# Attention scores with each head's queries padded by zeros to 128 rows, and the key mask added on VectorE

## The chip, the cores and the metric

One Trainium2 chip, all 8 cores. Each core computes 1024 of the 8192 tokens (half of one of four sequences). The metric is the device time in microseconds of the slowest core. TensorE multiplies, VectorE and ScalarE work on SBUF and PSUM, GpSimd (POOL) starts the weight transfers and sets memory, SyncE (SP) starts the other transfers.

## The reference

One layer of a streaming encoder: modulated normalisation, a token mixer of two head groups side by side, and a SwiGLU channel mixer. What matters here is the attention group: 16 heads of 64, where a chunk of 64 queries sees its own chunk and the 8 before, with a bias by relative position, and keys before the start of the sequence are masked out.

```python
k_pad = jnp.pad(k, ((0, 0), (pad, 0), (0, 0), (0, 0)))
def one_chunk(args):
    n, qc = args
    kb = lax.dynamic_slice_in_dim(k_pad, n * CHUNK, BAND, axis=1)
    vb = lax.dynamic_slice_in_dim(v_pad, n * CHUNK, BAND, axis=1)
    s = jnp.einsum('bthd,bjhd->bhtj', qc, kb).astype(jnp.float32) * scale + bias
    valid = band_pos >= (N_PAST_CHUNKS - n) * CHUNK
    s = jnp.where(valid, s, -jnp.inf)
    p = jax.nn.softmax(s, axis=-1).astype(vb.dtype)
    return jnp.einsum('bhtj,bjhd->bthd', p, vb)
```

Around it stand `h = layernorm(x) * (1 + scale1) + shift1`, `x = layernorm(ALPHA * x + gate1 * mix)`, and the same with the channel mixer.

## The kernel before

Each core holds 16 tiles of 128 tokens: tiles 0 to 7 are history, 8 to 15 its own. On a core with the first half of a sequence the history is zeros, and the input `valid` is 0 for it and 1 elsewhere. The program is one list of instructions for each engine, written out by hand, with semaphores between the engines (`Sig`: `inc` on an instruction, `at` the count to wait for).

Order of the work: modulation vectors from `w_ada` (the weights come by GpSimd's transfers, cast to bf16 on the way), normalisation and transposes, the recurrence over the history, then projections K, V and Q of attention group 0, the attention stage, the recurrence over the own tiles, the output projection, the channel mixer.

The attention stage has 4 groups `ga` of 4 heads and, in each, 8 query tiles T = 8 to 15. The heads of a group are two pairs. Keys lie in `kT` and queries in `qT` with the 64 features of a pair's first head on partitions 0 to 63 and those of the second on 64 to 127. A query tile sees 640 keys, tiles T-4 to T. Of these, the first (12 - T) x 128 belong to the history for T below 12 and may be invalid. `par = ga % 2` selects one of two sets of buffers; group ga + 1 is projected while group ga is attended.

One step (ga, T) on TensorE is: a piece of projection, P·V of the tile before (pair 1), another piece, `scores` of pair 1, `p_tr` of pair 0 (ten transposes of the exponentials, L956), a piece, `p_v` of pair 0 (L977), a piece, `scores` of pair 0 of the next tile, `p_tr` of pair 1, and `o_tr`. The pieces are units K, Q (L774: products of 512 columns), V (L778: 256 columns) and, in group 3, J (512 columns); half a unit `A` of the modulation (L730) stands ahead of some blocks.

`scores` writes the 2 x 640 scores of a pair into the three PSUM banks of `S3`. Its four products (L940) go over 64 rows each, and since the second bank holds the end of the first head and the start of the second, the fourth product waits (L937) for the first two. Where keys may be invalid, a product with `one_r` (one row of ones in each half) and `mrow` (0 or 30000 for each key) adds the mask in the same bank (L942). Queries are scaled by -0.125, so scores are negated and the mask is positive.

On VectorE `add_max` (L1940) subtracts the bias table into `sS` and takes the minimum of each head (L1945); ScalarE makes the exponentials (`p_exp`, into `Pb`), copies the transposed ones out of PSUM (`p_out`, into `PTb`), and shares the evacuation of the projections with VectorE (`proj`, L1445 and L1857 for Q). `sS` is a single buffer: the next add waits for the exponentials. GpSimd's queue starts all weight transfers in the order of `pool_prog`, each behind a wait for the unit that frees its buffer.

Of the kernel before, what the change touches and what calls it, by code (L numbers as in the profile page):

```python
# [20 lines left out]
KB = 1024  # L21
# [116 lines left out]
def emit_program(table):  # L138
# [97 lines left out]
    mrow = const("mrow", [128, 512], BF16)  # L236
    big_r = const("big_r", [128, 128], F32)
    one_r = const("one_r", [128, 128], BF16)
# [25 lines left out]
    qT = [sb("qT%d" % i, ATT[i] + 12 * KB, [128, 2, 1024], BF16) for i in range(2)]  # L264
# [160 lines left out]
    def pool_prog(g):  # L425
        p_const.inc(g.memset(epst[:], EPS), "eps")
        p_const.inc(g.memset(onec[:], 1.0), "one")
        p_const.inc(g.memset(big_r[:], NEG), "big")
        p_const.inc(g.memset(one_r[:], 0.0), "row0")
        g.wait_ge(p_const.h, p_const.at("row0"))  # L430
        p_const.inc(g.memset(one_r[0:1, :], 1.0), "rowa")
        p_const.inc(g.memset(one_r[64:65, :], 1.0), "row")
# [266 lines left out]
    def pe_prog(pe):  # L699
# [209 lines left out]
        def scores(ga, T, pair):  # L909
# [20 lines left out]
            invalid = (12 - T) * 128  # L930


            for hd, lo, hi in ((0, 512, 640), (1, 384, 640), (0, 0, 512), (1, 0, 384)):
                rows = slice(hd * 64, (hd + 1) * 64)
                q = qT[par][rows, pr, off:off + 128]
                if hd == 1 and lo == 0:
                    pe.wait_ge(pe_s.h, pe_s.at("shared", ga, T, pair))  # L937
                o_ = S3[:, hd * 640 + lo:hd * 640 + hi]
                m = min(max(invalid - lo, 0), hi - lo)
                mm = pe.matmul(o_, q, kT[par][rows, pr, off + lo:off + hi], start=True, stop=m == 0)  # L940
                if m > 0:
                    mm = pe.matmul(o_[:, 0:m], one_r[rows, :], mrow[rows, off + lo:off + lo + m], start=False, stop=True)  # L942
                if lo == 512:
                    pe_s.inc(mm, "shared", ga, T, pair)
# [41 lines left out]
        once(v_const, "mrow")  # L986
        once(p_const, "row")
# [309 lines left out]
    def act_prog(a):  # L1297
# [21 lines left out]
        a.wait_ge(p_const.h, p_const.at("row"))  # L1319
# [117 lines left out]
        def proj(kind, ga, *arg):  # L1437
            par = ga % 2
            bank = unit(kind, ga, *arg)
            if kind == "K":  # L1440
                tg, pr = arg
                ins = act(kT[par][:, pr, (tg - 1) * 512:tg * 512], bank, AF.Copy)
            elif kind == "Q":
                tq, pr = arg
                ins = act(qT[par][:, pr, tq * 512:(tq + 1) * 512], bank, AF.Copy, scale=-0.125)  # L1445
            elif kind == "V":
                ins = act(vt[par][:, arg[0] - 4, :], bank[:, 0:256], AF.Copy)
            else:
                ins = act(isb[:, ga - 8, 0:512], bank, AF.Copy)
            a_ev.inc(ins, kind, ga, *arg)  # L1450
# [300 lines left out]
    def dve_prog(v):  # L1751
# [28 lines left out]
        v.wait_ge(p_const.h, p_const.at("row"))  # L1780
        for i in range(4):
            ins = v.tensor_scalar(out=mrow[:, i * 128:(i + 1) * 128], in0=big_r[:], scalar1=valid[:, 4 + i:5 + i], scalar2=-NEG, op0=ALU.mult, op1=ALU.add)
        v_const.inc(ins, "mrow")
# [63 lines left out]
        def proj(kind, ga, *arg):  # L1847
# [80 lines left out]
        def add_max(ga, T, pair):  # L1928
# [487 lines left out]
```

## Time and profile before

| | us |
|---|---|
| median of 3 runs | 1992.34 |
| lowest of them | 1991.97 |
| the profiled execution | 1996.48 |
| its span, slowest core | 1994.9 |
| spans of the eight cores | 1990.5 to 1994.9 |

The profile is of the slowest core of one execution. A row of the timeline gives the start, the time from the first start to the last end, the engine, the line, what is written and read, the shapes and the count; rows of one line that follow each other are merged. The end of a product is the end of its latency, so products overlap in the records; the distance from start to start is the time that TensorE spends. PEld is the loading of weights into TensorE. Brackets give idle time of the engine ahead of the row and what ended it. In the chain of waits the pieces lie end to end.

### The profile page before, as it was taken

Reading aid. Unit: us, or ns where it says so; the run is one execution under the profiler, and the core shown is the slowest. Engines: PE = TensorE matmul, PEld = TensorE weight load, DVE = VectorE, ACT = ScalarE, POOL = GpSimd, SP = SyncE. Lnnn points to the kernel's source line nnn. Section 1 sums busy time; section 2 is a strip of 40 time slices with the busy share of each in tenths; the row PEclk is TensorE's granted clock in tenths of the full one; section 3 lists DMA queues with packets and bytes.
Section 4 is the critical chain, followed back from the end, with each engine's and each line's share of the span. In section 5 each row is a group of like instructions: output and inputs, shape, how many; then the busy total and the mean of one; then the engine's idle time right before and its main releaser. Section 6 shows DMA issues by size and latency. Waiting matters only on the chain.

```text
span 1994.9 us, 33041 instructions; the slowest of 8 cores (1990.5 to 1994.9 us)
## 1 busy us (share of the span) xinstructions
PE 1817.8 (91%) x12356; PEld 972.2 (49%) x12356; DVE 848.3 (43%) x1431; ACT 606.4 (30%) x1264; POOL 170.7 (9%) x330
## 2 busy tenths in 40 slices
PE   0148999999999999998998999999999999999997
PEld 0135666565656556664444444444444444444443
DVE  2035654687888846655698101000000110023068
ACT  2026452466666656663337100000000000000000
POOL 1110000101010011101010110110000001000000
PEclk9999999999999999999998999999999999999999
DMA  9999533475837276648895596665544455785675
GB/s 188 168 199 238 111 69 91 71 116 103 144 75 121 44 115 119 107 84 185 240 175 142 78 150 111 102 111 85 106 68 68 76 85 97 159 165 109 124 195 206
DMA packets 67420, 249.40 MB, mean 125 GB/s; under 512 B 8032, under 2 KB 8512, under 8 KB 61888
## 3 DMA queue, kind: packets, MB, share of 16 engines
q0 software_dynamic: 46080, 167.79, 52.2%
q1 hardware_dynamic: 21184, 79.50, 12.1%
q8 instruction: 102, 1.67, 0.3%
q14 instruction: 54, 0.44, 0.1%
HBM read 391.91 MB, written 23.12 MB: 208 GB/s over the span
## 4 chain that ended last, share of the span: by engine, by line
PE 79%; DMA 10%; DVE 4%; ACT 3%; issue 3%; POOL 0%; DVEq 0%; SPq 0%; ACTq 0%; POOLq 0%
PE pp_S L1240 15%; PE pp_ps L1240 15%; PE pp_ps L778 9%; PE pp_ps L774 9%; PE pp_H L1255 6%; PE pp_S L1255 6%; DMA sb_slot<-w_ada 6%; PE pp_ps L1255 4%; PE pp_S L774 2%; PE pp_H L956 2%; PE pp_S L940 2%; PE pp_S L778 2%; DMA mscr<-sb_modT 1%; DMA sb_x1p<-xs 1%; PE pp_ps L1150 1%
## 5 line engine op out<-in xcount | busy, mean ns | idle before, releaser
L1240 PE MATMUL pp_S<-sb_h2T,sb_half 128*128 128x512 bf16 x1408 | 313.3, 381 | 6.5 <-ACT sb_h2T L1299 6.5
L1240 PE MATMUL pp_ps<-sb_h2T,sb_half 128*128 128x512 bf16 x1408 | 311.0, 379 | 0.0
L774 PE MATMUL pp_ps<-sb_hT,sb_half 128*128 128x512 bf16 x1104 | 255.3, 383 | 7.1 <-DVE sb_hT L1769 5.3
L1240 PEld LDWEIGHTS pp_S<-sb_h2T,sb_half 128*128 128x128 bf16 x1408 | 137.5, 98 | 172.1 <-issue 9.9
L1240 PEld LDWEIGHTS pp_ps<-sb_h2T,sb_half 128*128 128x128 bf16 x1408 | 137.1, 98 | 163.8
L774 PEld LDWEIGHTS pp_ps<-sb_hT,sb_half 128*128 128x128 bf16 x1104 | 104.9, 99 | 122.8 <-issue 12.9
L778 PE MATMUL pp_ps<-sb_half,sb_hT 128*128 128x256 bf16 x1344 | 161.3, 274 | 0.0
L2173 DVE TENSOR_TENSOR sb_actT<-sb_sgb,pp_S 128x512 bf16<-128x512 f32 x44 | 30.2, 686 | 261.5 <-PE pp_S L1240 254.5
L2173 DVE TENSOR_TENSOR sb_actT<-sb_sgb,pp_ps 128x512 bf16<-128x512 f32 x44 | 30.2, 687 | 260.8 <-PE pp_ps L1240 260.8
L778 PEld LDWEIGHTS pp_ps<-sb_half,sb_hT 128*128 128x128 bf16 x1344 | 129.1, 98 | 15.0
L1255 PE MATMUL pp_H<-sb_ringE,sb_actT 128*128 128x512 bf16 x528 | 129.5, 379 | 0.0
L1255 PE MATMUL pp_S<-sb_ringE,sb_actT 128*128 128x512 bf16 x528 | 129.5, 379 | 0.0
L791 PE MATMUL pp_H<-sb_c_act,sb_slot 128*128 128x1 bf16 x512 | 14.8, 165 | 112.8 <-DMA sb_slot<-w_ada 112.8
L1299 ACT ACTIVATE sb_P<-sb_sS,sb_nmx 128x640 bf16<-128x640 f32 x128 | 105.0, 821 | 40.9 <-DVE sb_nmx L1945 40.7
L1940 DVE TENSOR_TENSOR sb_sS<-pp_S,sb_btab 128x1280 f32<-128x1280 f32 x64 | 95.5, 1491 | 32.0 <-PE pp_S L942 17.9
L1299 ACT ACTIVATE sb_sgb<-pp_S 128x512 f32<-128x512 f32 x44 | 26.3, 597 | 266.2 <-PE pp_S L1240 266.2
L1299 ACT ACTIVATE sb_sd<-sb_mv,sb_epst 128x1 f32<-128x1 f32 x24 | 7.0, 291 | 328.6 <-DVE sb_mv L2303 305.7
L1299 ACT ACTIVATE sb_sgb<-pp_ps 128x512 f32<-128x512 f32 x44 | 26.3, 597 | 264.1 <-PE pp_ps L1240 264.1
L1299 ACT ACTIVATE sb_PT<-pp_H 128x1280 bf16<-128x1280 bf16 x64 | 79.2, 1237 | 81.2 <-PE pp_H L956 81.2
L1945 DVE TENSOR_REDUCE sb_nmx<-sb_sS 128x1 f32<-128x640 f32 x128 | 98.9, 814 | 6.9 <-DVE sb_sS L1940 0.5
L1255 PE MATMUL pp_ps<-sb_ringE,sb_actT 128*128 128x512 bf16 x352 | 91.5, 379 | 1.1 <-DVE sb_actT L2173 1.1
L437 POOL DMA_DIRECT2D sb_half<-w_f x88 | 46.7, 548 | 508.2 <-PE pp_ps L1240 467.4
(209 smaller groups left out, 2255.0 us busy)
## 6 DMA issues: line engine op xcount, KB each, us to landing
sb_half<-w_f POOLq DMA_DIRECT2D x88, 512.0 KB, 12.9
sb_slot<-w_ada POOLq DMA_DIRECT2D x64, 512.0 KB, 16.5
sb_half<-w_in POOLq DMA_DIRECT2D x64, 512.0 KB, 14.9
sb_ringE<-w_f POOLq DMA_DIRECT2D x44, 512.0 KB, 9.7
sb_xb<-xs SPq DMA_DIRECT2D x16, 1024.0 KB, 18.2
sb_slot<-w_o POOLq DMA_DIRECT2D x20, 512.0 KB, 20.2
sb_adaR<-w_adam POOLq DMA_DIRECT2D x16, 512.0 KB, 9.5
sb_x1p<-xs SPq DMA_DIRECT2D x8, 1024.0 KB, 13.5
```

The source lines that it names most:

```text
L437: sem.inc(g.dma_start(out=flat[:, i * 2048:(i + 1) * 2048], in_=src[block, i]), *event, by=16)
L774: mm = pe.matmul(bank, w[:, kc, c0:c0 + 128], hT[tg][:, kc, :], start=kc == 0, stop=kc == 15)
L778: mm = pe.matmul(bank[:, 0:wd], hT[T // 4][:, kc, (T % 4) * 128:(T % 4 + 1) * 128], w[:, kc, c0:c0 + wd], start=kc == 0, stop=kc == 15)
L940: mm = pe.matmul(o_, q, kT[par][rows, pr, off + lo:off + hi], start=True, stop=m == 0)
L956: mm = pe.transpose(psP[:, hd, jb * 128:(jb + 1) * 128], Pb[pair][:, hd, jb * 128:(jb + 1) * 128], ident_b[:])
L1150: mm = pe.matmul(ps[b], oT[:, kc, T * 128:(T + 1) * 128], slot16[i][:, kc, :], start=kc == 0, stop=kc == 15)
L1240: mm = pe.matmul(ps[b_ + part], slot8[2 * i + part][:, kc, c0:c0 + 128], h2T[:, kc, th_ * 512:(th_ + 1) * 512], start=kc == 0, stop=kc == 15)
L1255: return pe.matmul(ps[T], actT[kc][:, T * 128:(T + 1) * 128], ringE[(n + 4) % 12][:, kc % 4, :], start=kc == 0, stop=kc == 43)
L1299: return a.activation(out=out, in_=in_, func=func, **kw)
L1940: v_add.inc(v.tensor_tensor(out=sS[:].rearrange("p h u -> p (h u)"), in0=S3[:, 0:1280], in1=btab[ga % 2][:, 2 * pair:2 * pair + 2, :].rear ...
L1945: v_max.inc(v.tensor_reduce(out=nmx[:, T % 2, h:h + 1], in_=sS[:, hd, :], axis=AX.X, op=ALU.min), ga, T, h)
L2173: v_act.inc(v.tensor_tensor(out=actT[j][:, th_ * 512:(th_ + 1) * 512], in0=sgb[n_ % 2][:], in1=ps[2 * ((n_ + 1) % 2) + 1], op=ALU.mult), j ...
```

## The change

Queries are kept in four buffers `qz[par][head]` of 128 partitions instead of two `qT[par]`: the head's 64 rows hold its queries, the other 64 hold zeros, which GpSimd writes once. Every score product then goes over all 128 rows of `kT`; the other head's keys meet zeros. The order is head 0 (512 and 128 columns), head 1 (384 and 256), without the wait for the shared bank. The mask products and their tiles `mrow`, `one_r`, `big_r` are dropped; a column `mcol` (0 or 30000, one value on all partitions) is added to the first (12 - T) x 128 scores of each head on VectorE, in one instruction with the bias, and the other columns take the bias as before. Each evacuation of Q becomes two, one for each head. The zeros of the second buffer set are written once the last normalised tile is through, as one of these buffers lies where its shift row was.

```diff
-    mrow = const("mrow", [128, 512], BF16)
-    big_r = const("big_r", [128, 128], F32)
-    one_r = const("one_r", [128, 128], BF16)
+    mcol = const("mcol", [128, 1], F32)
...
-    qT = [sb("qT%d" % i, ATT[i] + 12 * KB, [128, 2, 1024], BF16) for i in range(2)]
+    qz = [[sb("qz00", HT + 12 * KB, [128, 2, 1024], BF16), sb("qz01", RING + 24 * KB, [128, 2, 1024], BF16)],
+          [sb("qz10", W + 12 * KB, [128, 2, 1024], BF16), sb("qz11", OT + 26 * KB, [128, 2, 1024], BF16)]]
...
     def pool_prog(g):
         p_const.inc(g.memset(epst[:], EPS), "eps")
         p_const.inc(g.memset(onec[:], 1.0), "one")
-        p_const.inc(g.memset(big_r[:], NEG), "big")
-        p_const.inc(g.memset(one_r[:], 0.0), "row0")
-        g.wait_ge(p_const.h, p_const.at("row0"))
-        p_const.inc(g.memset(one_r[0:1, :], 1.0), "rowa")
-        p_const.inc(g.memset(one_r[64:65, :], 1.0), "row")
...
         load_v(0)
+        g.memset(qz[0][0][64:128, :, :], 0.0)
+        p_const.inc(g.memset(qz[0][1][0:64, :, :], 0.0), "qz", 0)
         load_k(1)
+        g.wait_ge(v_ln.h, v_ln.at("b", 15))
+        g.memset(qz[1][0][64:128, :, :], 0.0)
+        p_const.inc(g.memset(qz[1][1][0:64, :, :], 0.0), "qz", 1)
         load_v(1)
         load_q(1)
...
-            invalid = (12 - T) * 128
-            for hd, lo, hi in ((0, 512, 640), (1, 384, 640), (0, 0, 512), (1, 0, 384)):
-                rows = slice(hd * 64, (hd + 1) * 64)
-                q = qT[par][rows, pr, off:off + 128]
-                if hd == 1 and lo == 0:
-                    pe.wait_ge(pe_s.h, pe_s.at("shared", ga, T, pair))
-                o_ = S3[:, hd * 640 + lo:hd * 640 + hi]
-                m = min(max(invalid - lo, 0), hi - lo)
-                mm = pe.matmul(o_, q, kT[par][rows, pr, off + lo:off + hi], start=True, stop=m == 0)
-                if m > 0:
-                    mm = pe.matmul(o_[:, 0:m], one_r[rows, :], mrow[rows, off + lo:off + lo + m], start=False, stop=True)
-                if lo == 512:
-                    pe_s.inc(mm, "shared", ga, T, pair)
+            for hd, lo, hi in ((0, 0, 512), (0, 512, 640), (1, 0, 384), (1, 384, 640)):
+                mm = pe.matmul(S3[:, hd * 640 + lo:hd * 640 + hi], qz[par][hd][:, pr, off:off + 128], kT[par][:, pr, off + lo:off + hi], start=True, stop=True)
             pe_s.inc(mm, ga, T, pair)
...
-                ins = act(qT[par][:, pr, tq * 512:(tq + 1) * 512], bank, AF.Copy, scale=-0.125)
+                a.wait_ge(p_const.h, p_const.at("qz", par))
+                act(qz[par][0][0:64, pr, tq * 512:(tq + 1) * 512], bank[0:64, :], AF.Copy, scale=-0.125)
+                ins = act(qz[par][1][64:128, pr, tq * 512:(tq + 1) * 512], bank[64:128, :], AF.Copy, scale=-0.125)
...
-        for i in range(4):
-            ins = v.tensor_scalar(out=mrow[:, i * 128:(i + 1) * 128], in0=big_r[:], scalar1=valid[:, 4 + i:5 + i], scalar2=-NEG, op0=ALU.mult, op1=ALU.add)
+        v_const.inc(v.tensor_scalar(out=mcol[:], in0=valid[:, 4:5], scalar1=NEG, scalar2=-NEG, op0=ALU.mult, op1=ALU.add), "mcol")
...
-            v_add.inc(v.tensor_tensor(out=sS[:].rearrange("p h u -> p (h u)"), in0=S3[:, 0:1280], in1=btab[ga % 2][:, 2 * pair:2 * pair + 2, :].rearrange("p h u -> p (h u)"),
-                                      op=ALU.subtract), ga, T, pair)
+            scored, bias, cut = S3[:, 0:1280].rearrange("p (h u) -> p h u", h=2), btab[ga % 2][:, 2 * pair:2 * pair + 2, :], max(12 - T, 0) * 128
+            if cut > 0:
+                v.scalar_tensor_tensor(out=sS[:, :, 0:cut], in0=scored[:, :, 0:cut], scalar=mcol[:, 0:1], in1=bias[:, :, 0:cut], op0=ALU.add, op1=ALU.subtract)
+            v_add.inc(v.tensor_tensor(out=sS[:, :, cut:640], in0=scored[:, :, cut:640], in1=bias[:, :, cut:640], op=ALU.subtract), ga, T, pair)
```

VectorE's evacuation of Q changes as ScalarE's does.

## Rows read from the trace of the kernel before

**Rows 1.** Stretches: us, busy us of each engine, PEclk, DMA share, GB/s.
```profile
361.00:450.00 89.00, 87.97 (x897) 55.05 (x898) 71.08 (x112) 54.89 (x111) 7.36 (x14) 1.00 0.54 88
```

**Rows 2.** Chain of waits, 361 to 450 us: shares by line.
```profile
by line: PE pp_ps L774 39.7%; PE pp_ps L778 23.6%; PE pp_H L956 12.1%; PE pp_S L940 10.3%; PE pp_H L977 6.0%; PE pp_S L730 3.5%; PE pp_S L942 3.1%; issue 0.9%; PE pp_H L983 0.9%; DVE sb_qT L1857 0.8%
```

**Rows 3.** Timeline of TensorE from 361 us: start, us, line, shapes xcount.
```profile
367.31 1.89 PE L774 MATMUL pp_ps<-sb_hT,sb_half 128*128 128x512 bf16 x8
...
369.03 0.46 PE L977 MATMUL pp_H<-sb_vt,sb_PT 128*128 128x64 bf16 x10
369.32 1.89 PE L774 MATMUL pp_ps<-sb_hT,sb_half 128*128 128x512 bf16 x8
371.15 0.44 PE L940 MATMUL pp_S<-sb_kT,sb_qT 64*128 64x128 bf16 x3
...
371.94 0.73 PE L956 MATMUL pp_H<-sb_ident_b,sb_P 128*128 128x128 bf16 x10
372.50 1.89 PE L774 MATMUL pp_ps<-sb_hT,sb_half 128*128 128x512 bf16 x8
...
381.55 0.44 PE L940 MATMUL pp_S<-sb_kT,sb_qT 64*128 64x128 bf16 x3
...
382.28 0.73 PE L956 MATMUL pp_H<-sb_ident_b,sb_P 128*128 128x128 bf16 x10
...
393.74 0.44 PE L940 MATMUL pp_S<-sb_kT,sb_qT 64*128 64x128 bf16 x3
...
394.43 0.73 PE L956 MATMUL pp_H<-sb_ident_b,sb_P 128*128 128x128 bf16 x10
```

**Rows 4.** Timeline around a block without mask, TensorE and its weight loads (PEld).
```profile
579.46 1.89 PE L774 MATMUL pp_ps<-sb_hT,sb_half 128*128 128x512 bf16 x8
...
581.28 0.69 PE L940 MATMUL pp_S<-sb_kT,sb_qT 64*128 64x128 bf16 x4
...
581.63 0.09 PEld L940 LDWEIGHTS pp_S<-sb_kT,sb_qT 64*128 64x128 bf16 x1 [0.24 <-issue]
...
581.91 0.73 PE L956 MATMUL pp_H<-sb_ident_b,sb_P 128*128 128x128 bf16 x10
```

**Rows 5.** Chain of waits, 300 to 362 us: start, us, line, count.
```profile
336.14 3.45 PE pp_ps L774 x16
...
346.50 1.75 PE pp_ps L778 x16
```

**Rows 6.** Timeline, group 2, T=10: second exponentials and transposes of both pairs.
```profile
564.73 0.81 ACT L1299 ACTIVATE sb_P<-sb_sS,sb_nmx 128x640 bf16<-128x640 f32 x1
...
566.34 0.73 PE L956 MATMUL pp_H<-sb_ident_b,sb_P 128*128 128x128 bf16 x10
...
570.11 0.81 ACT L1299 ACTIVATE sb_P<-sb_sS,sb_nmx 128x640 bf16<-128x640 f32 x1
...
571.43 0.73 PE L956 MATMUL pp_H<-sb_ident_b,sb_P 128*128 128x128 bf16 x10
```

**Rows 7.** Timeline, group 2, T=11 and 12: query evacuations and what follows each.
```profile
576.37 0.59 ACT L1299 ACTIVATE sb_qT<-pp_ps 128x512 bf16<-128x512 f32 x1
...
577.76 1.24 ACT L1299 ACTIVATE sb_PT<-pp_H 128x1280 bf16<-128x1280 bf16 x1 [0.80 <-PE pp_H L956]
...
581.46 0.69 DVE L1857 TENSOR_SCALAR sb_qT<-pp_ps 128x512 bf16<-128x512 f32 x1
...
582.29 1.49 DVE L1940 TENSOR_TENSOR sb_sS<-pp_S,sb_btab 128x1280 f32<-128x1280 f32 x1
```

**Rows 8.** Timeline of GpSimd: the start, and around 347 us.
```profile
1.12 0.21 POOL L428 MEMSET sb_big_r<- 128x128 f32 x1
...
2.14 6.47 POOL L437 DMA_DIRECT2D sb_slot<-w_ada  x12
...
347.05 1.06 POOL L437 DMA_DIRECT2D sb_half<-w_in  x2 [48.58 <-PE pp_ps L774]
```

**Rows 9.** Groups by line, VectorE: busy us, mean ns of one, idle before.
```profile
L1803 DVE SCALAR_TENSOR_TENSOR sb_xb<-sb_xb,sb_mv,sb_S1bc 128x2048 f32<-128x2048 f32 x8 | 18.7, 2343 | 0.0
```

More of the change, by code:

```diff
@@ L984, in o_tr @@
             pe_tr.inc(mm, "onb", ga, T)
-        once(v_const, "mrow")
-        once(p_const, "row")
         for ga in range(4):
@@ L1318, in act_prog @@
         a.wait_ge(consts.h, consts.at("first"))
-        a.wait_ge(p_const.h, p_const.at("row"))
+        a.wait_ge(p_const.h, p_const.at("one"))
         tables_silu()
@@ L1779, in dve_prog @@
         v_const.inc(v.tensor_scalar(out=nq[:], in0=lbt[:], scalar1=0.25, scalar2=-0.25, op0=ALU.mult, op1=ALU.add), "nq")
-        v.wait_ge(p_const.h, p_const.at("row"))
-        for i in range(4):
-            ins = v.tensor_scalar(out=mrow[:, i * 128:(i + 1) * 128], in0=big_r[:], scalar1=valid[:, 4 + i:5 + i], scalar2=-NEG, op0=ALU.mult, op1=ALU.add)
-        v_const.inc(ins, "mrow")
+        v_const.inc(v.tensor_scalar(out=mcol[:], in0=valid[:, 4:5], scalar1=NEG, scalar2=-NEG, op0=ALU.mult, op1=ALU.add), "mcol")
+        v.wait_ge(p_const.h, p_const.at("one"))
         def x_norm(T):
@@ L1856, in proj @@
                 tq, pr = arg
-                ins = v.tensor_scalar(out=qT[par][:, pr, tq * 512:(tq + 1) * 512], in0=bank, scalar1=-0.125, scalar2=None, op0=ALU.mult)
+                v.wait_ge(p_const.h, p_const.at("qz", par))
+                v.tensor_scalar(out=qz[par][0][0:64, pr, tq * 512:(tq + 1) * 512], in0=bank[0:64, :], scalar1=-0.125, scalar2=None, op0=ALU.mult)
+                ins = v.tensor_scalar(out=qz[par][1][64:128, pr, tq * 512:(tq + 1) * 512], in0=bank[64:128, :], scalar1=-0.125, scalar2=None, op0=ALU.mult)
             elif kind == "V":
@@ L1939, in add_max @@
                 v.wait_ge(a_exp.h, a_exp.at(*before_a(ga, T), 3))
-            v_add.inc(v.tensor_tensor(out=sS[:].rearrange("p h u -> p (h u)"), in0=S3[:, 0:1280], in1=btab[ga % 2][:, 2 * pair:2 * pair + 2, :].rearrange("p h u -> p (h u)"),
-                                      op=ALU.subtract), ga, T, pair)
+            scored, bias, cut = S3[:, 0:1280].rearrange("p (h u) -> p h u", h=2), btab[ga % 2][:, 2 * pair:2 * pair + 2, :], max(12 - T, 0) * 128
+            if ga == 0 and T == 8 and pair == 0:
+                v.wait_ge(v_const.h, v_const.at("mcol"))
+            if cut > 0:
+                v.scalar_tensor_tensor(out=sS[:, :, 0:cut], in0=scored[:, :, 0:cut], scalar=mcol[:, 0:1], in1=bias[:, :, 0:cut], op0=ALU.add, op1=ALU.subtract)
+            v_add.inc(v.tensor_tensor(out=sS[:, :, cut:640], in0=scored[:, :, cut:640], in1=bias[:, :, cut:640], op=ALU.subtract), ga, T, pair)
             v.wait_ge(v_add.h, v_add.at(ga, T, pair))
```

## The prediction

> **What bounds the kernel now.** I read the busy time by stretches first. In the attention stage (361 to 713 us of the trace) TensorE is busy 87.97 of the first 89.00 us at a granted clock of 1.00, VectorE 71.08 and ScalarE 54.89 [rows 1]. Then the chain of waits over the same 89 us: its shares are all TensorE lines (projections L774 and L778, transposes L956, scores L940, mask products L942) with 0.9% of issue and 0.8% of one VectorE evacuation [rows 2]. So this stage is as long as TensorE's own list of work, and a change there is priced by what it does to the distance between two starts on TensorE. I therefore read the timeline of TensorE around a score block, from the end of the stream ahead to the first transpose behind.
>
> A stream's length comes from long runs in the chain: 16 products of 512 columns take 3.45 us, 0.216 each, and 16 of 256 take 1.75, 0.109 each [rows 5]. Ten transposes of 128 columns start at 371.94 and the next projection at 372.50, so 0.056 each, with a weight load of its own for each and no gap behind [rows 3].
>
> Now a block at T=9. The eight projections ahead start at 369.32, so their streams end at 369.32 + 8 x 0.216 = 371.05; the first score product starts at 371.15, the first transpose at 371.94 [rows 3]. The block takes 0.10 + 0.79 = 0.89 us. The same reading gives 0.73 + 0.10 = 0.83 at T=10 (381.55 to 382.28) and 0.69 + 0.10 = 0.79 at T=11 (393.74 to 394.43) [rows 3]. For T=12, where no mask product is left, the streams ahead end at 579.46 + 1.73 = 581.19 and the block runs from 581.28 to 581.91: 0.09 + 0.63 = 0.72 us [rows 4]. The 1280 score columns, taken one after the other, are 0.216 + 0.056 + 0.163 + 0.109 = 0.544 us (384 columns put halfway between 256 and 512). So the block that runs two heads at once on 64 rows each is already longer than the same columns in a row. Where it goes: about 0.09 passes before the first score product; the weight load of the fourth product starts only at 581.63, behind 0.24 of idle, because that product waits for the two that share its bank [rows 4]; and the first transpose comes late as well. An ordinary change of line has no such gap: eight projections from 367.31 end their streams at 369.04 and the P·V products start at 369.03, ten of them take 0.29, and projections follow at 369.32 [rows 3], with a wait ahead of them too.
>
> The Trainium skill (TensorEngine Tiling (Array Packing), Key Properties) says "Mode switching requires drain"; the gaps of 0.09 at the edge of each block of 64-row products and none at the P·V products agree with it.
>
> **The change part by part.** There are 64 score blocks (4 groups, 8 tiles T, 2 pairs), two for each T in each group, so 8 blocks for each T.
>
> Score products. Four products over 128 rows, no wait inside, no mask product, all in the shape of their neighbours. I take each block as 0.544 with no gap. Saved: T=9 0.89 - 0.54 = 0.34 (rounded down, the gap read as 0.095); T=8 the same, taken from T=9, though it has one mask product more; T=10 0.28; T=11 0.24; T=12 to 15 0.18. Sum: 8 x (0.34 + 0.34 + 0.28 + 0.24) = 9.6, and 32 x 0.18 = 5.8: 15.4 us. The other end: both gaps stay (0.19 a block), which makes 0.73 and saves only what the mask products cost, 8 x (0.16 + 0.16 + 0.10 + 0.06) = 3.8. I take 15.4, since the P·V block is the nearest row for 128-row products behind a wait.
>
> The mask on VectorE. Each of the 32 masked adds becomes two instructions over the same 1280 elements. One tensor-tensor of 1280 takes 1.49 us and a scalar-tensor-tensor of 2048 takes 2.34 [rows 7, 9], so 1.16 and 1.14 ns an element all in; I add 0.1 to 0.2 for the second instruction. It lies beside TensorE. Whether it shows depends on the slack of the transposes: the second exponential ends at 564.73 + 0.81 = 565.54 and the transposes start at 566.34, slack 0.80; for the other pair 570.92 against 571.43, slack 0.51 [rows 6]. The shorter blocks bring the transposes nearer by two blocks' saving, 0.28 + 0.24 at this place, which leaves about 0.0 less 0.1 of the longer add. But the first five of the ten transposes read the head whose exponential is done 0.8 earlier, and they last 0.28. So I price it at nothing; if the add were 0.3 longer the difference would come straight onto the path, 32 times.
>
> The queries' evacuation. 16 evacuations become two instructions each, on half the partitions with the same 512 elements: 0.69 on VectorE, 0.59 on ScalarE [rows 7]. Does half the partitions cost half? The bounds are 0 and 0.69 more; I take 0.65, full length with a little overlap. The last one before the stage is on the path (VectorE is the one non-PE line of the chain [rows 2]): +0.65. In the stage, VectorE's evacuation at 581.46 ends 0.14 before the next add starts at 582.29 [rows 7], so that add starts some 0.6 late and eats the slack of 0.5 to 0.8 above; six such places. ScalarE's at 576.37 ends at 576.96, and the copy of the transposed block that follows starts at 577.76 behind 0.80 of idle [rows 7], which hides a second 0.59 barely. Behind both wait the exponentials and P·V. Bounds 0 to 0.5 for each of six steps, 0 to 3; I take 0.8.
>
> Ends of the stage. In the first and the last half-step TensorE waits for the add and exponentials whatever it saves: of the 0.34, 0.34 and 0.18 saved there I give back 0.5 (0 to 0.9).
>
> GpSimd. Ahead of the first weight transfer its queue loses four memsets and a wait: the first removed one starts at 1.12 and the first transfer at 2.14 [rows 8], so it can start up to 0.9 earlier. The path begins with this transfer, so I take -0.8 (0 to -0.9). The four new memsets (2048 elements on 64 partitions) cost at most 2048/128 x 0.21 = 3.4 us each by the row of 128 elements [rows 8]. Two stand ahead of the load of group 1's keys, in the 48.58 us that the queue idles before 347.05 [rows 8]; two stand behind that load and ahead of the values and queries of group 1, needed at the third and fifth step of the stage, over 30 us later. Their wait for the last normalised tile is met by then, as the keys' projection before it reads that tile. Nothing.
>
> The mask row's four VectorE instructions at the start become one; TensorE waits there for weights, so nothing.
>
> Sum: -15.4 + 0.65 + 0.8 + 0.5 - 0.8 = -14.2 us. The profiled execution took 1996.5 us in all (span 1994.9), so it would take 1982.3. That execution lies 4.1 above the median of the runs, 1992.3, and I carry the difference over: **1978.1 us**.
>
> **The rivals.** First, *the gaps are not the change of shape but the waits* that stand at both ends of a block (for the add before, for the exponential behind), and stay. Then 3.8 is saved instead of 15.4: 1992.3 - 3.8 + 0.65 - 0.8, and next to no slack is used up, 1988.4. For it: both ends do have a wait. Against it: the P·V block has one and no gap [rows 3].
>
> Second, slower than before: *what is lost is the concurrence of the two heads*. Suppose the block's rest, 0.72 - 0.27 = 0.45 (the 640 columns that each head would stream side by side), is overhead of any score block. Then the new one takes 0.54 + 0.45 = 0.99: 64 x 0.27 = +17.3, less 3.8 for the masks, +14: 2006. It decides from a block of 0.78 upwards, today's mean over the 64. For it: the first three products do start together, at 581.28 [rows 4]. Against it: the fourth starts alone, and a rest of 0.45 has no place in the neighbouring blocks.
>
> The Trainium skill (TensorE: Matmul & The Clock Gate, the table under Why this matters for your kernels) advises for fewer than 128 rows to put products in distinct row groups so that they run at once; that is the second rival's rule, by which this change would come out at 2006. The rows show the gain eaten by the edges and the shared bank.
>
> Third, *the mask add becomes the bound*: a scalar-tensor-tensor that reads PSUM at half the rate of rows 9 (no row shows one on a wide tile) would be longer by 1.07, 0.80, 0.53 and 0.27 at T=8 to 11. Less 0.1 to 0.2 of slack, that is 8 x 2.2 = +18 on the forecast, 1996.
>
> **How the numbers follow.** Forecast as worked out: 0.72. Gaps stay: 0.14. Concurrence lost: 0.06. Mask add at half rate: 0.05. Something else: 0.03. The forecast's own bounds: at the low end no stall and no loss at the ends, 1978.1 - 1.3 - 0.65 = 1976; at the high end 3 us of stalls instead of 0.8, no gain at the start and 0.9 at the ends, 1978.1 + 3.4 = 1981.5. Executions of the same program lie up to 4 us apart (1992.0 to 1996.5), so 1972 to 1985. With the first rival, which the range must hold to leave out less than 2 in 10, it is 1971 to 1990. Two per cent, about what a measurement of this kernel can tell from no change, is 40 us: every case above lies inside, so within 2% gets 0.97, slower 0.02, faster 0.01.
>
> **What would show it.** Right: in the profile after, the score block from the end of the stream ahead to the first transpose is 0.54 to 0.56 us at every T, with no idle of the weight loads; the stage ends about 14 us earlier from its start; the masked add is two rows that sum to 1.6. Wrong: a block of 0.73 (first rival), of about 1.0 (second), or transposes that now wait for exponentials through all T below 12 (third). If the stage shrinks and the total does not, something later, most likely the weight transfers, holds the path, and the gaps will stand behind 713 us.

## The result and the profile after

The changed kernel takes 1982.9 us (median of 4 runs, 1981.35 to 1984.45), 0.9948 of the kernel before [0.9935, 0.9961]: 10.4 us less than the 1993.3 us that is the median of 4 runs of that kernel, where 14.2 were forecast. One of those four runs took 2312 us, in a slower state that this program has now and then whatever the kernel, and medians quoted below leave such runs out: the other three (1992.0, 1992.3, 1994.2) have a median of 1992.3, and the difference is then 9.4. On the chip of e10 it is 10.3 (1992.5, median of 5 runs, against 1982.3). The profiled execution took 1982.34 us, span 1980.8 on core 6.

A measure that does not depend on how long the weights take at the start is the *stage*: from the first score product to the first gate projection behind the last transposes. It is 350.1 us before (349.9 to 350.5 on the eight cores) and 338.7 after (338.6 to 338.8): 11.4 less. Ahead of it TensorE idles longer, 2.28 us for 1.16. So -11.4 + 1.1 = -10.3, which is the measured difference within its spread.

The stretch of [rows 1] in the profile after, with the same columns (core 6):

```profile
361.00:450.00 89.00, 87.91 (x937) 59.55 (x936) 74.95 (x128) 59.37 (x119) 6.35 (x12) 1.00 0.52 94
```

The shares of the chain over it, as in [rows 2]:

```profile
by line: PE pp_ps L773 28.4%; PE pp_ps L777 23.6%; PE pp_S L930 8.7%; PE pp_H L942 8.2%; PE pp_H L963 5.5%; issue 5.4%; PE pp_S L729 4.4%; DVE sb_sS L1931 4.3%; DVE sb_nmx L1935 3.3%; ACT sb_PT L1283 1.4%; DVE sb_sS L1930 1.1%; ACT sb_P L12
```

TensorE is as busy as before, but VectorE went from 71.08 to 74.95, and the chain, which was all TensorE in [rows 2], now passes through the add (L1931, L1930) and the minimum (L1935) for 8.7%. In this stretch the slack of [rows 6] is used up.

Timeline of TensorE, core 6, one score block with its neighbours, to be read as [rows 3]:

```profile
369.49 1.89 PE L773 MATMUL pp_ps<-sb_hT,sb_half 128*128 128x512 bf16 x8
371.22 0.45 PE L963 MATMUL pp_H<-sb_vt,sb_PT 128*128 128x64 bf16 x10
371.51 1.89 PE L773 MATMUL pp_ps<-sb_hT,sb_half 128*128 128x512 bf16 x8
373.24 0.71 PE L930 MATMUL pp_S<-sb_kT,sb_qz 128*128 128x512 bf16 x4
373.78 0.72 PE L942 MATMUL pp_H<-sb_ident_b,sb_P 128*128 128x128 bf16 x10
```

Eight streams of 0.216 from 371.51 end at 373.24, where the scores start; the transposes follow 0.54 later. Over the 64 blocks of core 3 the distance from the first score product to what follows sums to 34.72 us (median 0.543), before to 44.26. The gap ahead of a block, which the 63 blocks behind running streams had, is gone: 0.07 to 0.10 each, 0.09 on average. That is 9.5 + 63 x 0.09 = 15.2 us saved, 15.4 forecast. So 15.2 - 11.4 = 3.8 us are given back inside the stage, where 1.3 were forecast.

The largest part stands at the start of the stage. First the timeline of VectorE on core 3, the last evacuation ahead of it:

```profile
353.05 0.68 DVE L1842 TENSOR_SCALAR sb_qz<-pp_ps 64x512 bf16<-64x512 f32 x1 [6.91 <-PE pp_ps L773]
353.74 0.69 DVE L1843 TENSOR_SCALAR sb_qz<-pp_ps 64x512 bf16<-64x512 f32 x1
```

The timeline of TensorE from there:

```profile
354.80 0.70 PE L930 MATMUL pp_S<-sb_kT,sb_qz 128*128 128x512 bf16 x4 [2.28 <-DVE sb_qz L1843]
355.33 5.30 PE L773 MATMUL pp_ps<-sb_hT,sb_half 128*128 128x512 bf16 x16
360.47 0.71 PE L930 MATMUL pp_S<-sb_kT,sb_qz 128*128 128x512 bf16 x4
```

Its granted clock in three single microseconds (columns: stretch, us, PE busy, clock, DMA share, GB/s):

```profile
354.00:355.00 1.00, 0.20 (x1) 1.00 0.66 45
...
356.00:357.00 1.00, 1.00 (x4) 0.50 1.00 184
...
359.00:360.00 1.00, 1.00 (x6) 1.00 1.09 205
```

Behind the 2.28 us of idle the clock is granted at 0.50, its level of 1.2 GHz, and 16 projections take 5.14 us (355.33 to 360.47) that take 3.45 at 2.4 GHz [rows 5]. From the first block to the second it is 5.58 to 5.68 us on all eight cores. Before it was 4.33 with a longer block, behind 1.16 of idle and at full clock:

```profile
361.56 0.43 PE L940 MATMUL pp_S<-sb_kT,sb_qT 64*128 64x128 bf16 x3 [1.16 <-DVE sb_qT L1857]
...
365.89 0.44 PE L940 MATMUL pp_S<-sb_kT,sb_qT 64*128 64x128 bf16 x3
```

The prices by group of instructions answer to [rows 7, 9] (columns as there):

```profile
L1931 DVE TENSOR_TENSOR sb_sS<-pp_S,sb_btab 128x1280 f32<-128x1280 f32 x32 | 47.7, 1491 | 6.6 <-PE pp_S L930 4.9 <-issue 0.8
...
L1930 DVE SCALAR_TENSOR_TENSOR sb_sS<-pp_S,sb_mcol,sb_btab 128x768 f32<-128x768 f32 x8 | 8.1, 1018 | 2.2 <-PE pp_S L930 1.6 <-issue 0.3
...
L1843 DVE TENSOR_SCALAR sb_qz<-pp_ps 64x512 bf16<-64x512 f32 x8 | 5.6, 695 | 0.1
L1842 DVE TENSOR_SCALAR sb_qz<-pp_ps 64x512 bf16<-64x512 f32 x8 | 5.5, 683 | 12.7 <-PE pp_ps L773 12.1 <-issue 0.4
...
L1931 DVE TENSOR_TENSOR sb_sS<-pp_S,sb_btab 128x512 f32<-128x512 f32 x8 | 5.4, 680 | 0.0
```

An evacuation on half the partitions takes the full time: 683 and 695 ns on 64, 691 on 128 before. A masked add is 1018 + 680 = 1698 ns at T=9 against 1491, some 0.13 longer on the clock since the two overlap by 0.07; the half rate of the third rival does not show.

GpSimd starts its first transfer at 1.62 instead of 2.14 [rows 8]. The first weight product starts at 23.16 on core 3, before at 27.37.

### The profile page after: what moved, and what is told of

Same layout as the page of the kernel before. It is cut to its first block, busy times and chain, and to the rows that moved or that the text cites. A ratio compares the mean times of both kernels' runs of the same rounds, so it can differ in the third digit from the quotient of the medians.

```text
span 1980.8 us, 32893 instructions; the slowest of 8 cores (1976.3 to 1980.8 us)
## 1 busy us (share of the span) xinstructions
PE 1806.0 (91%) x12284; PEld 982.1 (50%) x12284; DVE 855.9 (43%) x1468; ACT 610.6 (31%) x1272; POOL 177.3 (9%) x330
## 4 chain that ended last, share of the span: by engine, by line
PE 78%; DMA 10%; DVE 5%; ACT 3%; issue 3%; POOL 0%; DVEq 0%; SPq 0%; ACTq 0%; POOLq 0%
PE pp_S L1224 15%; PE pp_ps L1224 15%; PE pp_ps L777 9%; PE pp_ps L773 8%; PE pp_H L1239 6%; PE pp_S L1239 6%; DMA sb_slot<-w_ada 5%; PE pp_ps L1239 4%; PE pp_S L773 2%; PE pp_S L777 2%; PE pp_S L930 2%; PE pp_H L942 2%; DMA sb_x1p<-xs 2%; DMA mscr<-sb_modT 1%; PE pp_ps L1134 1%
## 5 line engine op out<-in xcount | busy, mean ns | idle before, releaser
L1935 DVE TENSOR_REDUCE sb_nmx<-sb_sS 128x1 f32<-128x640 f32 x128 | 98.9, 814 | 7.3 <-DVE sb_sS L1931 0.9
L2281 DVE TENSOR_TENSOR sb_sgb<-pp_ps,sb_g2bc 128x512 f32<-128x512 f32 x8 | 5.5, 688 | 186.2 <-PE pp_ps L1239 186.2
```

The source lines that it names most:

```text
L1935: v_max.inc(v.tensor_reduce(out=nmx[:, T % 2, h:h + 1], in_=sS[:, hd, :], axis=AX.X, op=ALU.min), ga, T, h)
```

## The experiments

My theory: the blocks save what was forecast, and part of it is given back by (a) the lower clock that follows the longer idle ahead of the stage, (b) the longer masked add, (c) evacuations in a row; the early start on GpSimd is worth nothing. The rivals stand in the expectations. What each run gave ("block to block" is from the first score block to the second, full clock unless said):

| run | stage, us | idle ahead | block to block | ratio to before |
|---|---|---|---|---|
| before | 350.1 | 1.16 | 4.33 | |
| after | 338.7 | 2.28 | 5.58 to 5.68, all 8 cores | 0.9948 [0.9935, 0.9961] |
| e1 mask alone | 346.9 | 1.16 | 4.17 | 1.001 [0.9984, 1.0035] |
| e2 rows alone | 345.0 | 1.93 to 1.96 | 4.43; 6.11 on one core | 0.9983 [0.9974, 0.9993] |
| e3 start alone | 350.2 | 1.16 | 4.33 | 0.9999 [0.9988, 1.0009] |
| e4 last unit shared | 336.7 | 1.69 | 3.99 | 0.995 [0.9926, 0.9973] |
| e5 all units shared | 337.2 | 1.23 to 1.26 | 3.99 | 0.9931 [0.991, 0.9953] |
| e6 idle filled | 337.9 | 1.40 to 1.44 | 3.99 | 0.9943 [0.9926, 0.9959] |
| e7 no mask | 337.8 | 2.28 | 5.68; 3.99 on one core | 0.9942 [0.9924, 0.996] |
| e8 no shared bank | 334.5 | 1.16 | 3.98 | 0.9921 [0.9905, 0.9937] |
| e9 both shapes | 336.1 | 1.69 | 3.99 | 0.9938 [0.9918, 0.9958] |
| e10 after again | 338.7 | 2.28 | 5.64 to 5.68; 3.99 on two | 0.9938 [0.9913, 0.9963] |
| e11 as e4 | 336.6 | 1.69 | 3.99 | 0.9925 [0.9897, 0.9953] |
| e12 as e9 | 336.1 | 1.69 | 3.99 | 0.9921 [0.9893, 0.9949] |

**e1, the mask alone.** The kernel before with the mask added on VectorE as in the change; the products stay over 64 rows.

```diff
-                mm = pe.matmul(o_, q, kT[par][rows, pr, off + lo:off + hi], start=True, stop=m == 0)
-                if m > 0:
-                    mm = pe.matmul(o_[:, 0:m], one_r[rows, :], mrow[rows, off + lo:off + lo + m], start=False, stop=True)
+                mm = pe.matmul(o_, q, kT[par][rows, pr, off + lo:off + hi], start=True, stop=True)
...
```

> The mask goes to VectorE as in the change; score products stay on 64 rows with the wait for the shared bank, one buffer of queries, one evacuation each, start of GpSimd's queue as before. My theory (the change of product shape costs 0.19 us a block): every block is 0.72 to 0.73 us with both gaps of 0.09, so 8 x (0.16 + 0.16 + 0.10 + 0.06) = 3.8 us less in the attention stage, 346 instead of 350 us from the first score product to the first projection behind the stage; ratio 0.998. Rival (the gain of the change is mostly the mask products, the rows matter little): the stage becomes some 10 us shorter, ratio 0.995. Rival (the longer masked add takes the slack): under 2 us less.

The stage is 3.2 us shorter: 3.6 in the blocks (3.8 forecast), less 0.4 of transposes that wait. The ratio cannot tell it from nothing. The larger part is not the mask.

**e2, the rows alone.** The changed products, but the mask stays a product, over 128 rows; shown against the kernel before.

```diff
-            for hd, lo, hi in ((0, 512, 640), (1, 384, 640), (0, 0, 512), (1, 0, 384)):
+            for hd, lo, hi in ((0, 0, 512), (0, 512, 640), (1, 0, 384), (1, 384, 640)):
...
-                mm = pe.matmul(o_, q, kT[par][rows, pr, off + lo:off + hi], start=True, stop=m == 0)
+                mm = pe.matmul(o_, qz[par][hd][:, pr, off:off + 128], kT[par][:, pr, off + lo:off + hi], start=True, stop=m == 0)
```

> Queries padded by zeros and products over 128 rows as in the change, but the mask stays on TensorE as products over 128 rows behind the score products; start of GpSimd's queue nearly as before (one memset less). My theory: a block without mask is 0.546 us, as in the changed kernel; with mask its columns come in a row, 1024, 768, 512 and 256 columns more at T=8 to 11, which is 0.43, 0.32, 0.22 and 0.11 us, so 0.98, 0.87, 0.76 and 0.66 against 0.89, 0.89, 0.83 and 0.79 before: 32 x 0.18 + 8 x (-0.09 + 0.02 + 0.07 + 0.13) = 6.8 us less in the blocks; less 1.6 for the lower clock at the start of the stage and about 1 of stalls, the stage is 4 us shorter, ratio 0.998. If the lower clock after the longer idle is chance, it is absent here. Rival (gaps come from the waits and stay for masked blocks): masked blocks 0.19 longer than these.

The stage is 5.1 shorter, 4 forecast; in the blocks 6.5 are saved, 6.8 forecast. The two halves give 3.2 + 5.1 = 8.3 of the 11.4: with the mask still on TensorE the wide products save less, since at T=8 a block with both takes 0.98, longer than the 0.79 + 0.10 of before. One core of the eight shows the lower clock, behind 1.96 of idle, and its stage is 1.4 longer (346.4).

**e3, the start alone.** The kernel before with four memsets of GpSimd's queue moved behind its first three weight blocks.

```diff
-        for nb in range(8):
-            load_ada(nb)
+        for nb in range(3):
+            load_ada(nb)
+        p_const.inc(g.memset(big_r[:], NEG), "big")
...
+        for nb in range(3, 8):
+            load_ada(nb)
```

> The kernel before, with the four memsets for the mask moved behind the first three weight loads of GpSimd's queue; nothing else. In the two profiles TensorE's first projection began 3 us earlier in the changed kernel (139.1 against 142.1 us, mean of eight cores), though the queue begins only 0.9 earlier. If the earlier start does it, the first projection begins at about 139 here too and the time is 3 us less, ratio 0.9985; if it is the spread of executions, 0 to 0.9 us less on average and any figure from 139 to 142 in one profile. The stage stays 350 us.

The first and the eighth weight block in the timeline of TensorE, core 3 of e3:

```profile
23.31 1.84 PE L793 MATMUL pp_H<-sb_c_act,sb_slot 128*128 128x1 bf16 x64 [23.31 <-DMA sb_slot<-w_ada]
...
119.33 1.85 PE L793 MATMUL pp_H<-sb_c_act,sb_slot 128*128 128x1 bf16 x64 [10.29 <-DMA sb_slot<-w_ada]
```

The first block is 4 us earlier than before, as in the changed kernel, and the whole time stands still. The start of the last product of the eighth block, mean of eight cores, says why: 121.1 in e3, 121.5 after, and 121.5 in e1, whose first block comes at 29.6. The transfers between set it. Before it was 124.8: that one execution was 3 us long in this stretch, and this is most of the 4.1 by which it lay above the median (e9, on another chip, has 124.1 again).

**e4 and e11, the last evacuation shared.** The changed kernel; of the last query unit ahead of the stage ScalarE writes head 0 while VectorE writes head 1.

```diff
+                if ga == 0:
+                    pe.wait_ge(a_ev.h, a_ev.at("Qlast"))
...
+        last = unit("Q", 0, 1, 1)
+        a_ev.inc(act(qz[0][0][0:64, 1, 512:1024], last[0:64, :], AF.Copy, scale=-0.125), "Qlast")
...
+                if name != ("Q", 0, 1, 1):
+                    v.tensor_scalar(out=qz[par][0][0:64, pr, tq * 512:(tq + 1) * 512], in0=bank[0:64, :], scalar1=-0.125, scalar2=None, op0=ALU.mult)
```

> The changed kernel, with the last evacuation of queries ahead of the attention stage split: ScalarE takes the first head, VectorE the second, at the same time. My theory: TensorE's idle ahead of the first score product falls from 2.28 to about 1.6 us or less, the granted clock stays at its upper level, and the first projection of the stage takes 3.5 instead of 5.1 us: 0.65 earlier start and 1.6 shorter stage (337 instead of 338.6), ratio against the kernel before about 0.9937. Rival (the clock falls by something else, for instance by the shape of the products): the start moves by 0.65 and the stage stays at 338.6.

> The changed kernel with the last query evacuation shared by two engines, once more. By the stage (-2.0) and the idle ahead of it (-0.6) it should take 2.6 us less than the changed kernel: ratio 0.9935. If the total does not follow the stage (its first run gave 0.995), what is gained ahead of 693 us is lost behind it.

The idle falls to 1.69, the clock stays up on all 16 cores of both runs, and the stage is 2.0 shorter. On one chip the changed kernel took 1982.3 us (6 runs, 1981.3 to 1983.0) and this one 1979.6 (6 runs, 1978.7 to 1981.1): 2.7 for the 2.6 that stage and idle give. In the first of the two runs the ratio alone (0.995) did not show it. Not all of the 2.0 is the clock: beside cores of the changed kernel that kept it (e10, 337.7) the stage is still 1.1 shorter, for a reason that has nothing to do with the sharing (below, *pauses*).

**e10, the changed kernel again**, had an experiment in it that I had not set up: the same program and the same idle of 2.28, and the clock fell on six cores only.

> The changed kernel once more, on one chip beside the two that follow, so that whole times can be compared and not stages alone: stage 338.7 us, lower clock behind the first score block on all cores, ratio 0.9948 as before (0.9935 to 0.9961).

Timeline of TensorE, core 1 of e10:

```profile
355.22 0.70 PE L930 MATMUL pp_S<-sb_kT,sb_qz 128*128 128x512 bf16 x4 [2.28 <-DVE sb_qz L1843]
355.76 5.30 PE L773 MATMUL pp_ps<-sb_hT,sb_half 128*128 128x512 bf16 x16
360.90 0.71 PE L930 MATMUL pp_S<-sb_kT,sb_qz 128*128 128x512 bf16 x4
361.44 0.72 PE L942 MATMUL pp_H<-sb_ident_b,sb_P 128*128 128x128 bf16 x10
```

And core 0:

```profile
353.16 0.70 PE L930 MATMUL pp_S<-sb_kT,sb_qz 128*128 128x512 bf16 x4 [2.29 <-DVE sb_qz L1843]
353.69 3.62 PE L773 MATMUL pp_ps<-sb_hT,sb_half 128*128 128x512 bf16 x16
357.15 0.71 PE L930 MATMUL pp_S<-sb_kT,sb_qz 128*128 128x512 bf16 x4
357.87 0.44 PE L942 MATMUL pp_H<-sb_ident_b,sb_P 128*128 128x128 bf16 x5
358.68 0.44 PE L942 MATMUL pp_H<-sb_ident_b,sb_P 128*128 128x128 bf16 x5 [0.37 <-ACT sb_P L1283]
```

At full clock the projections are 1.69 shorter, but the transposes then come before their exponentials are done: 0.18 at their start and 0.53 between the two heads go back. The stage is 337.7 on those two cores and 338.7 on the six: the lower clock costs 1.0 us net, not 1.7.

**e6, the idle filled.** The evacuations stay two in a row; eight products of 256 columns, whose result nobody reads, stand ahead of the first block.

```diff
+        pe.wait_ge(a_mod.h, a_mod.at("T1"))
+        for i in range(8):
+            pe.matmul(ps[7][:, 256:512], ident_b[:], hT[3][:, i, 0:256], start=True, stop=True)
```

> The changed kernel with eight products of 256 columns, whose result nobody reads, between the last query projection and the first score block, where TensorE idles 2.28 us for two evacuations in a row on VectorE. The evacuations stay as they are. My theory: the products take 0.87 of the idle, the rest of 1.4 is too short for the granted clock to fall, the first projection of the stage takes 3.5 instead of 5.1 and the stage 337 instead of 338.6, with the first score product where it was: 1981 us. Rival (the lower clock belongs to the first block of 128-row scores or to what else starts there, not to the idle): 5.1 and 338.6 stay.

Timeline of TensorE, core 3 of e6 (the first row is the eight products):

```profile
355.65 1.04 PE L905 MATMUL pp_H<-sb_hT,sb_ident_b 128*128 128x256 bf16 x8
358.09 0.70 PE L933 MATMUL pp_S<-sb_kT,sb_qz 128*128 128x512 bf16 x4 [1.41 <-DVE sb_qz L1846]
358.63 3.62 PE L773 MATMUL pp_ps<-sb_hT,sb_half 128*128 128x512 bf16 x16
```

The clock stays up on all eight cores: it is the idle, not the block. The stage is 0.8 shorter, not the 1.6 that I expected before I had counted the waits for the exponentials.

**e7, no mask.** `cut` is 0, so every add is one instruction, and keys before the start of the sequence are not masked.

```diff
-            scored, bias, cut = S3[:, 0:1280].rearrange("p (h u) -> p h u", h=2), btab[ga % 2][:, 2 * pair:2 * pair + 2, :], max(12 - T, 0) * 128
+            scored, bias, cut = S3[:, 0:1280].rearrange("p (h u) -> p h u", h=2), btab[ga % 2][:, 2 * pair:2 * pair + 2, :], 0
```

> The changed kernel with the mask left out: every add is one instruction of 1280 elements, and keys before the start of the sequence are not masked. It prices the second instruction of the masked add. My theory: the transposes of the 32 masked steps wait 0.02 to 0.1 less each and the one of the first step 0.3 less, so the stage takes 337.6 instead of 338.6; the lower clock behind the first block stays. If the masked add cost nothing, as I forecast, the stage stays at 338.6.

337.8 on the seven cores at the lower clock, 0.9 below the changed kernel (336.7 on the core that kept the clock, 1.0 below). That is not the price of the second instruction. On core 3 0.35 of it is a wait at T=12, where no key is masked and the add is one instruction in both kernels, and 0.5 (0.23, 0.10 and 0.18, in groups 2 and 3) are waits that are gone in e4 too, where the adds are as in the changed kernel. All four stand behind pauses of VectorE that fall elsewhere in e7 (below, *pauses*). What is left for the add is 0.14 at T=9 and, at full clock, 0.12 in the first step.

**e5, all query units shared.**

```diff
+    def evacs(name):
+        if name[0] == "Q":
+            return [(a_ev, a_ev.at(*name)), (v_ev, v_ev.at(*name))]
+        return [evac(name)]
...
```

> The changed kernel with every evacuation of queries shared: ScalarE writes head 0 and VectorE head 1, at the same time, for all 16 units. My theory: ahead of the first score block TensorE idles 1.7 us as with the last unit alone shared (2.28 in the changed kernel), the granted clock does not fall behind it, and the stalls of 0.34 to 0.52 us that the two instructions in a row caused at T=12 and 13 go too, so the stage, from its first score product to the first gate projection behind it, takes 336.0 (338.6 in the changed kernel, 336.65 with only the last unit shared): 1979 us, ratio 0.993. Rival: an evacuation that needs both engines waits for the later of two queues, so every query unit comes late and the stage takes 337.5 or more.

The idle falls to 1.25 (0.35 of the difference to e4 is a pause that falls elsewhere here) and the clock stays up, but the stage, 337.2, is 0.5 longer than with the last unit alone shared. At T=12 two stalls go (0.53 and 0.34), and four of 0.33 to 0.44 come at neighbouring steps and in other groups: nearer to my rival than to my 336.0.

**e8, 64 rows without the shared bank.** e1 with the products in another order, and the last 128 keys of the first head scored with the second head's queries and keys, so that each bank is written from one half of the rows and nothing waits.

```diff
-            for hd, lo, hi in ((0, 512, 640), (1, 384, 640), (0, 0, 512), (1, 0, 384)):
...
-                if hd == 1 and lo == 0:
-                    pe.wait_ge(pe_s.h, pe_s.at("shared", ga, T, pair))
...
+            for hd, lo, hi in ((1, 384, 640), (0, 0, 512), (1, 512, 640), (1, 0, 384)):
...
+                o_ = S3[:, 512:640] if lo == 512 else S3[:, hd * 640 + lo:hd * 640 + hi]
```

> The kernel before with the mask on VectorE and 64-row products, and without the wait for the shared bank: the last 128 keys of the first head are scored with the second head's queries and keys (a wrong result for them), so that each bank is written from one half of the rows. The order is 256 columns of head 1, 512 of head 0, 128 and 384 of head 1. My theory: the two heads then run side by side, the block from the end of the stream ahead to the first transpose takes 0.09 + 768 x 0.00042 + 0.09 = 0.50 us, against 0.72 with the wait and 0.546 over 128 rows, and the stage is 64 x 0.2 = up to 13 us shorter than with the mask on VectorE alone (346.8). Rival (products of different rows do not overlap in such an order, the wait is not what holds them): 0.72 stays and the stage stays at 346.8.

Timeline of TensorE, core 3, one block of e1:

```profile
367.92 1.89 PE L774 MATMUL pp_ps<-sb_hT,sb_half 128*128 128x512 bf16 x8
369.74 0.70 PE L938 MATMUL pp_S<-sb_kT,sb_qT 64*128 64x128 bf16 x4
370.39 0.72 PE L952 MATMUL pp_H<-sb_ident_b,sb_P 128*128 128x128 bf16 x10
```

And the same block of e8:

```profile
366.24 1.89 PE L774 MATMUL pp_ps<-sb_hT,sb_half 128*128 128x512 bf16 x8
368.06 0.50 PE L936 MATMUL pp_S<-sb_kT,sb_qT 64*128 64x256 bf16 x4
368.49 0.73 PE L948 MATMUL pp_H<-sb_ident_b,sb_P 128*128 128x128 bf16 x10
```

0.65 falls to 0.43 (over the 64 blocks -0.20 each, 12.7 us), and the stage to 334.5, 4.2 lower than the changed kernel. With the gap ahead of it a block takes 0.43 + 0.09 = 0.52, so only 1.1 of these 4.2 is the blocks; the rest lies outside them, in the lower clock and the waits that the changed kernel has and e8 has not. So the two heads do run side by side: 1280 columns take 0.43, in a row they take 0.54. What made that dear was the wait for the bank between them. The Trainium skill (TensorEngine Tiling (Array Packing), Gotcha 1: PSUM Pressure) says that different row tiles cannot access the same PSUM bank at the same time and that software must synchronize; the 0.20 a block that go with the wait and its order of products are the price of this here.

**e9 and e12, both shapes.** e4 with the second head's scores 256 words further on: 128 columns of each head in the bank between them over 128 rows, 512 of each in banks of their own over 64 rows. The half units `A` move to another bank. Nothing is left out.

```diff
+            for hd, lo, hi in ((0, 512, 640), (1, 0, 128), (0, 0, 512), (1, 128, 640)):
+                rows = slice(0, 128) if hi - lo == 128 else slice(hd * 64, hd * 64 + 64)
+                mm = pe.matmul(SH[:, hd * 896 + lo:hd * 896 + hi], qz[par][hd][rows, pr, off:off + 128], kT[par][rows, pr, off + lo:off + hi], start=True, stop=True)
...
```

> The changed kernel with its last query evacuation shared by ScalarE and VectorE (336.65 us of stage) and blocks of both shapes. The second head's scores lie 256 words further on, so that each head has a bank of its own for 512 columns and both have 128 columns in the bank between. The two products of 128 columns in the shared bank go over 128 rows with zeros, one after the other; the two of 512 columns go over 64 rows each, in banks of their own, without a wait. Nothing is left out of the computation. My theory (64-row products of two heads run side by side wherever no bank is shared, and a change of shape costs 0.09 each way): the block from the end of the stream ahead to the first transpose takes 0.107 + 0.095 + 0.213 + 0.09 = 0.505 us against 0.546, 64 x 0.04 = 2.6 less, so 334.0 of stage, 1977 us, ratio 0.992. Some of it can go to the transposes that wait for exponentials: up to 336. Rival (two heads only overlap in blocks all of one shape): the 512 columns come one after the other, 0.72 a block, stage 347 and 1990 us.

> Blocks of both shapes with the last query evacuation shared, once more on the same chip: stage 336.1 us, 2.6 us of stage and 0.6 of idle less than the changed kernel, ratio 0.9932. If it stands no lower than the kernel with the evacuation alone, the 0.6 us of stage between them cannot be told by the whole time.

Timeline of TensorE, core 3 of e9:

```profile
396.68 1.89 PE L774 MATMUL pp_ps<-sb_hT,sb_half 128*128 128x512 bf16 x8
398.40 0.60 PE L934 MATMUL pp_SH<-sb_kT,sb_qz 128*128 128x128 bf16 x4
398.93 0.73 PE L946 MATMUL pp_SH<-sb_ident_b,sb_P 128*128 128x128 bf16 x10
```

No gap ahead (396.68 + 1.73 = 398.41), and 0.53 for the block, where 0.505 was expected and 0.543 is that of the changed kernel. Of 0.014 x 64 = 0.9 saved, 0.4 goes back into transposes that wait; the stage is 0.5 to 0.6 shorter than with e4. On the chip of e10 it took 1978.6 us (5 runs, 1978.2 to 1980.0), 3.6 less than the changed kernel, and is the quickest complete version; from e11 (1979.6) the whole time hardly tells it apart.

## Why the prediction was right or wrong

*The bound and the blocks: right.* 15.2 us of 15.4, a block of 0.54 at every T, no gap. The first rival falls: the edge gaps went although the waits at both ends stayed. The second falls as priced (its 0.99 a block was 0.54), but e8 shows what it was right about: the concurrence of the heads is worth as much as the wide products as soon as no bank is shared. The rule that I set beside it, of the Trainium skill (TensorE: Matmul & The Clock Gate, Why this matters for your kernels), to put products of fewer than 128 rows in distinct row groups, does not fail here because products do not overlap, but because of the edges and the shared bank: 0.52 in e8 against 0.54. The third falls: 1.70 us in two rows, full rate.

*The evacuation ahead of the stage: right in kind, too small.* "+0.65" measured 1.1 of idle. 0.70 is the second instruction. The other 0.42 passes between the last projection and the first of the two instructions (0.53 us, before 0.11). VectorE has seen the projection's end, and takes up its next wait, for the zeros, only 0.42 later, though these zeros had been written 58 us earlier; in e2 the same two waits are 0.07 apart. So 0.07 is the wait that the change adds, and 0.35 is a pause.

*What followed from it: the step that failed.* I priced the idle as idle. On 21 of the 24 cores that show 2.28 (after, e7, e10) the clock fell behind it, on 1 of 8 behind 1.93 to 1.96 (e2), on none of those with 1.72 and less. The pause has a part in it, as without its 0.35 the idle would be that of e2. Net 1.0 us of stage, shown by e10 within one program, and 0.8 by e6.

*Pauses: not in the prediction, 1.5 us of the stage.* VectorE and ScalarE pause at places that go by a count. In all fourteen profiled executions, on all eight cores, every idle of 0.2 to 0.6 us on these two that no wait accounts for stands at one of the records that lie 128 apart in the engine's own order (waits counted too, from 0: 443, 571, 699 and so on); it is about 0.4 on VectorE and 0.32 on ScalarE where nothing hides a part. Behind a running instruction or a real wait no pause shows. A record more or less moves every later pause to another instruction. An example is the minimum behind an add of group 2, which waits for nothing but that add. In the changed kernel, core 3:

```profile
549.69 0.95 DVE L1931 TENSOR_TENSOR sb_sS<-pp_S,sb_btab 128x768 f32<-128x768 f32 x1
551.09 1.54 DVE L1935 TENSOR_REDUCE sb_nmx<-sb_sS 128x1 f32<-128x640 f32 x2 [0.46 <-DVE sb_sS L1931]
```

And the same place in e4, core 3, which has one record less on VectorE and two more on ScalarE; the minimum follows 0.10 behind the add:

```profile
547.29 0.95 DVE L1936 TENSOR_TENSOR sb_sS<-pp_S,sb_btab 128x768 f32<-128x768 f32 x1
548.34 1.54 DVE L1940 TENSOR_REDUCE sb_nmx<-sb_sS 128x1 f32<-128x640 f32 x2
```

The 1.1 us by which e4's stage is shorter at equal clock are six waits of 0.1 to 0.3 at places that its edit does not touch: three follow such pauses of VectorE, three of ScalarE, and in e4 these fall elsewhere. The wait of 0.35 at T=12 follows a pause in front of a query evacuation; it is there in e4 and gone in e7, as the pause is. Before, TensorE waited behind no pause by more than 0.1: the slack covered them. What makes the pauses, and whether they are there without the profiler, no run shows; that each of these waits belongs to one is read from the traces, and no run moved the pauses alone.

*The longer add: priced at nothing, costs 0.1 to 0.3* (e7: 0.14, and 0.12 at full clock). I had the terms, a slack of 0.0 less 0.1, and rounded that to nothing.

*Stalls and ends: 1.3 forecast, 1.3 left* as the rest, 3.8 - 1.0 (clock) - 1.5 (pauses), with the longer add in it. The parts were not measured one by one, so that the sum agrees may be luck. A stall of the forecast kind, in the timeline of the changed kernel at T=12 of group 0 on core 3: ScalarE's two evacuations hold its copy of the transposes back, and P·V waits for that; at such a place in group 2 [rows 7] had 0.80 of idle.

```profile
403.43 1.18 ACT L1283 ACTIVATE sb_qz<-pp_ps 64x512 bf16<-64x512 f32 x2
...
404.63 1.24 ACT L1283 ACTIVATE sb_PT<-pp_H 128x1280 bf16<-128x1280 bf16 x1
...
406.01 0.45 PE L963 MATMUL pp_H<-sb_vt,sb_PT 128*128 128x64 bf16 x10 [0.18 <-ACT sb_PT L1283]
```

*GpSimd's start: -0.8 forecast, 0 measured* (e3). The path does not begin with the first transfer; the later ones set it.

*The sum.* -14.2 + 0.8 (start) + 0.2 (blocks) + 0.5 (idle) + 1.0 (clock) + 1.5 (pauses) = -10.2, for 9.4 to 10.4 less as measured. The profiled executions alone differ by 1996.48 - 1982.34 = 14.1, which looks like the forecast and is not: 3 us of it is the long start of that one execution before. Against the medians the forecast of 1978.1 was 4.8 low, of which 4.0 are these terms; the other 0.8 is less than what runs of one kernel differ by.

## What to carry to other kernels

Price an instruction that is added ahead of a stage by the idle it makes on TensorE and by what the clock does behind it; where the next work can be moved or the evacuation be shared by two engines, do that (here 0.6 us of idle and 1.0 of clock; the other 1.1 of e4 is where its pauses happen to fall). Where a change shortens the bounding engine's blocks, count the slack of the loop beside it once more with the shorter blocks: what had 0.5 us of cover before has none after. Before a wait of a few tenths is put down to an edit, look whether an engine ahead of it paused with nothing to wait for, and whether the edit only moved that pause. Heads of 64 rows packed side by side were quicker here than the wide products (0.52 a block against 0.54) as soon as no PSUM bank was shared between them, and slower (0.72) with a shared one; look at the layout of the banks before giving up on either form.

## What was not expected of the hardware

The clock fell to its half level behind 2.28 us of idle on 21 of 24 cores, and the same program on the same chip kept it on two of eight. VectorE and ScalarE pause with nothing to wait for, mostly for 0.4 and 0.3 us, and only at records of their queues that lie 128 apart. A slower TensorE hid 0.7 of its own 1.7 us, as the exponentials that it would have waited for were done meanwhile. In e9 the block took 0.53 for 0.505: either the changes of shape inside it came to more than the 0.09 + 0.09 that I had read at the edges of whole blocks, or the 512 columns of two heads to more than 0.213, and no run here parts the two.
